# Ninety-six further TensorE products of other widths ahead of the sixth unit of a decoder step

## The chip, the cores and the metric

The kernel runs on one core of one Trainium2 chip. The metric is the device time of one execution in microseconds (us). Before the change it is 2180.24 us, the median of three runs that lie between 2179.7 and 2180.3.

## The reference, cut to what matters

The program is one inference step of a two-layer decoder (one attention/short-convolution layer, one gated-linear-attention/pooling layer, each with a SwiGLU feed-forward), for a prompt of 256 tokens and 8 decoding requests of one token each, so 264 tokens in all. What matters here is the first large projection of layer 0:

```
h = rms_norm(x, norm_mix[0])            # x: 264 tokens x 2048
z = h @ w_in_even                       # 2048 x 4608
zq, zk, zv, zb, zc, zh = split(z)
q = rope(rms_norm(zq)), k = rope(rms_norm(zk)), v = zv
y = concat([attention(q, k, v), zb * conv3(zc * zh)]) @ w_out_even
x = x + y;  x = x + (silu(h2 @ wg) * (h2 @ wu)) @ wd
```

All weights and activations are float32.

## The kernel before, in words

Activations lie transposed: features on the 128 partitions, the 264 tokens along the free axis. Every projection is cut into units. A unit is a block of 256 rows by 512 columns of a weight matrix. Each float32 operand is split into a high and a low part that are both stored in the reduced form fp32r: the weights into `whi` and `wlo`, the activations into `xh` and `xl` (`hh` and `hl` for later stages). A product is then hi·hi + hi·lo + lo·hi, accumulated in PSUM.

A unit goes through four engines. SyncE's queue loads it into `raw` (L503), ScalarE (ACT in the profile) writes `whi` (L475), VectorE (DVE) writes `wlo` (L488), TensorE (PE) multiplies. `raw`, `whi` and `wlo` are rings of four slots (`RING`), so ScalarE may split unit n only when TensorE has finished unit n-4 (`units_done`), and the load of a slot waits for `lo_done`. In TensorE's program a unit is the function `unit`: 16 products with `whi` (L604: for each of four column tiles two with `xh`, two with `xl`) and 8 with `wlo` (L610), 24 in all. Each has a stationary operand of 128 columns and 264 moving columns.

The layer-0 input projection is a loop `for u in range(EVEN_GROUPS * IN_UNITS)` of 72 units, nine groups of eight. Group 0 writes PSUM banks 0 to 3, group 1 banks 4 to 7. In group 0 each unit also waits for its own part of the activations (`xl_done`), which ScalarE (L1041) and VectorE (L1405) produce two chunks at a time; the unnormalised x times the gain is used, and the root-mean-square factor is applied when a group is taken out of PSUM. Its sum is formed on TensorE inside unit 8 (`norm_sum`, L637: two full float32 products of 132 moving columns). Between later units stand other small products: `qk_sum` (L653), the transposes `kv_T` (L661), attention (L679 to L700) and the decode attention (L712, L716). The output of every engine is in program order; only the semaphores tie them together.

The buffers `xh` and `xl` are called `xh_t` and `xl_t` in the code where they are seen as 8 pairs of chunks, each pair 576 columns apart, of which 528 are used.

Of the kernel before, what the change touches and what calls it, by code (L numbers as in the profile page):

```python
# [34 lines left out]
P = 128  # L35
# [14 lines left out]
COLS = 512  # L50
RING = 4
# [7 lines left out]
U_EVEN = 0  # L59
# [80 lines left out]
def decoder_step(nc, a, o):  # L140
# [6 lines left out]
    with ctx:  # L147
        def sem(name):
            return ctx.enter_context(nc.semaphore(name))
# [5 lines left out]
        def put(name, shape, at, dt=F32):  # L155
            size = 1
            for s in shape[1:]:
                size *= s
            size *= 2 if dt == BF16 else 4
            used[name] = (at, at + size)  # L160
            return nc.alloc_sbuf_tensor_at(name, shape, dt, offset=at)

        def after(name):
            return (used[name][1] + 31) // 32 * 32

        x = put("x", [P, KC, T], 1024)
        xh_t = put("xh", [P, KC // 2, PAIR], after("x"), F32R)
        xl_t = put("xl", [P, KC // 2, PAIR], after("xh"), F32R)
        xh, xl = ([z[:, c // 2, (c % 2) * T:(c % 2 + 1) * T] for c in range(KC)] for z in (xh_t, xl_t))
        raw = put("raw", [P, RING, 2 * COLS], after("xl"))  # L170
        whi = put("whi", [P, RING, 2 * COLS], after("raw"), F32R)
# [101 lines left out]
        ps = ctx.enter_context(nc.psum_tensor("ps", [P, 8, 512], F32))  # L273
# [6 lines left out]
        hi_done = sem("hi_done")  # L280
# [130 lines left out]
        def at_turn(eng, i, step, first):  # L411

            if i is None:
                return first
            return i * step + first if isinstance(i, int) else eng.snap(i * step + first)
# [172 lines left out]
        def _(pe):  # L588
# [4 lines left out]
            def unit(n, yhi, ylo, k0, bank, first, last, i=None, step=0, taken=None, single=False, inside=None):  # L593


                s = n % RING
                by_tile = single and last
                pe.wait_ge(lo_done if by_tile else hi_done, at_turn(pe, i, step, n + 1))

                def hi_part(t):  # L600
                    for m, r in enumerate((yhi, ylo)):
                        for kk in range(2):
                            c = kk * COLS + t * P
                            pe.matmul(ps[:, bank + t, 0:T], whi[:, s, c:c + P], r[k0 + kk],  # L604
                                      start=first and kk == 0 and m == 0, stop=False)

                def lo_part(t):
                    for kk in range(2):
                        c = kk * COLS + t * P
                        mm = pe.matmul(ps[:, bank + t, 0:T], wlo[:, s, c:c + P], yhi[k0 + kk],  # L610
                                       start=False, stop=last and kk == 1)
                    return mm

                for t in range(4):
                    if taken is not None and t < 3:
                        pe.wait_ge(evac_t, taken[0] + t)
                    if taken is not None and t == 3:
                        pe.wait_ge(evac_g, taken[1])
                    hi_part(t)
                    if t == 1 and inside is not None:  # L620
                        norm_sum(inside)
                    if by_tile:
                        mm = lo_part(t)
                        if t < 3:
                            mm.then_inc(tile_done, 1)
                if not by_tile:
                    pe.wait_ge(lo_done, at_turn(pe, i, step, n + 1))
                    for t in range(4):
                        mm = lo_part(t)
                mm.then_inc(units_done, 1)  # L630

            def norm_sum(m):

                pe.wait_ge(acc_sum, m + 1)
                if m == 0:
                    for k in range(2):
                        mm = pe.matmul(ps[:, k, T:T + T // 2], ones[:, :], acc4[:, 0, k * (T // 2):(k + 1) * (T // 2)], start=True, stop=True)  # L637
                else:
                    mm = pe.matmul(ps[:, 4, 0:T], ones[:, :], acc4[:, 0, :], start=True, stop=True)
                mm.then_inc(ss_done, 1)  # L640


            def qk_sum(q, n):

                pe.wait_ge(qsq, q + 1)
                if q == 0:
                    pe.wait_ge(std_done, 1)
                if q == 0:
                    pe.wait_ge(d_cst, 32)
                if q:  # L650
                    pe.wait_ge(qstd, q)
                for t in range(n):
                    mm = pe.matmul(ps[:, qbank(q) + t, 0:T], blk, sq4[:, t, :], start=True, stop=True)  # L653
                mm.then_inc(qss, 1)

            def kv_T():
                pe.wait_ge(qstd, 3)
                pe.wait_ge(evac_g, G_EVEN + 3)
                for q in range(2):
                    for p in range(2):  # L660
                        mm = pe.transpose(ps[:, 4, (2 * q + p) * P:(2 * q + p + 1) * P], vF[:, p, q * P:(q + 1) * P], ident)  # L661
                mm.then_inc(kv_ps, 1)
# [56 lines left out]
            def dec_probs_T():  # L719
                pe.wait_ge(pS_ok, 1)  # L720
                pe.transpose(ps[:, 6, 0:P], pS[:, 0:P], ident)
                pe.matmul(ps[:, 5, P:P + HD], by_half, dg[:, :], start=True, stop=True).then_inc(pTS_ps, 1)
# [13 lines left out]
                pe.transpose(ps[:, 5, 0:P], sT[:, :], ident).then_inc(oR_T, 1)  # L736


            for u in range(EVEN_GROUPS * IN_UNITS):
                g, j = divmod(u, IN_UNITS)  # L740
                if g == 0:
                    pe.wait_ge(xl_done, j + 1)
                if g == 2 and j == 0:
                    pe.wait_ge(qstd, 1)
                unit(U_EVEN + u, xh, xl, 2 * j, 4 if g == 1 else 0, j == 0, j == IN_UNITS - 1, single=True,
                     taken=(3 * g - 2, G_EVEN + g) if g > 2 and j == 0 else None, inside=0 if u == 8 else None)
                for q, n in enumerate((2, 2, 1)):
                    if u == (11, 17, 25)[q]:
                        qk_sum(q, n)
                if u == 30:  # L750
                    kv_T()
                i, at = divmod(u - ATT, 8)
                if 0 <= i < 4 and at == 0:
                    scores(i)
                if 0 <= i < 4 and at == 5:
                    probs_T(i)
                if 0 <= i < 4 and at == 6:
                    attend(i)
                if u == 64:
                    dec_scores()  # L760
                if u == 66:
                    dec_probs_T()
                if u == 67:
                    dec_attend()
                if u == 68:
                    dec_out_T()
# [198 lines left out]
            for q, (col, s0) in enumerate(zip(ODD_COLS, ODD_FIRST)):  # L965
                G = G_ODD + q
                units = IN_UNITS if col is not None else 2
                for j in range(units):
                    s = s0 + j
                    n = U_ODD + s  # L970
                    if col is None:

                        pe.wait_ge(lo_done, n + 1)
                        for k in range(0, 8, 2):
                            for m, r in enumerate((xh, xl)):
                                for kk in (k, k + 1):
                                    mm = pe.matmul(ps[0:96, 7, 0:T], by_rank(whi, n)[:, kk, 0:96], r[8 * j + kk],  # L977
                                                   start=j == kk == m == 0, stop=j == 1 and kk == 7 and m == 1)
# [1062 lines left out]
```

## Time and profile before

| | value |
|---|---|
| median of three runs | 2180.24 us (2179.7 to 2180.3) |
| profiled execution, first to last instruction | 2178.1 us |
| TensorE busy | 2173.1 us (100%), 18164 instructions |
| TensorE weight loads busy | 2154.9 us (99%), 18164 |
| VectorE busy | 1214.0 us (56%) |
| ScalarE busy | 944.5 us (43%) |
| DMA | 405.29 MB, 186 GB/s on average |
| granted TensorE clock | 1.000 |

The profile gives the span from the first instruction to the last as the time of the profiled execution; the runs' median is 2.1 us above it. "Busy" of TensorE is the union of its matmuls, which overlap: one matmul is recorded as 283 ns long although a new one starts much sooner. So TensorE's pace is read from the starts of rows, not from the durations.

### The profile page before, as it was taken

To read this page: it belongs to the slowest core of one execution; us is meant where nothing else is said; L and a number is where in the kernel's file an instruction comes from. 1 tells how busy PE (TensorE), PEld (TensorE's weight loads), DVE (VectorE), ACT (ScalarE), POOL (GpSimd) and SP (SyncE) were. 2 spreads that over 40 slices of the span, in tenths; PEclk is the share of its full clock that TensorE was granted. 3 is DMA by queue.
4 is the path that set the end of the run, shared out by engine and by line. 5 is a ranking of instruction groups with operands and counts; after the bars stand their busy time and mean duration, and the time that the engine had idled before them with its cause. 6 is when DMAs were issued, how large, how long until landed. Compare 5 with 4: busy or idle time off the path is not lost.

```text
span 2178.1 us, 43527 instructions
## 1 busy us (share of the span) xinstructions
PE 2173.1 (100%) x18164; PEld 2154.9 (99%) x18164; DVE 1214.0 (56%) x1298; ACT 944.5 (43%) x1057; POOL 23.4 (1%) x35
## 2 busy tenths in 40 slices
PE   9999999999999999999999999999999999999999
PEld 9999999999999999999999999999999999999999
DVE  7777655555555555454465675565555555544443
ACT  7545445434443443443354444453443343433332
POOL 0001000000000000000000010000000000000000
PEclk9999999999999999999999999999999999999999
DMA  7665565565555655556564675556556566555664
GB/s 250 207 204 155 166 194 183 170 197 183 180 182 177 185 182 183 183 176 192 184 215 152 203 239 186 183 171 195 184 179 183 178 184 183 176 190 194 194 192 128
DMA packets 218331, 405.29 MB, mean 186 GB/s; under 512 B 15600, under 2 KB 29680, under 8 KB 218064
## 3 DMA queue, kind: packets, MB, share of 16 engines
q1 hardware_dynamic: 201952, 385.22, 56.8%
q10 hardware_dynamic: 16272, 18.52, 2.6%
q8 instruction: 83, 1.36, 0.2%
q14 instruction: 24, 0.20, 0.0%
HBM read 395.83 MB, written 9.93 MB: 186 GB/s over the span
## 4 chain that ended last, share of the span: by engine, by line
PE 99%; DVE 0%; issue 0%; ACT 0%; POOL 0%; DVEq 0%; ACTq 0%; POOLq 0%
PE ps L604 64%; PE ps L610 32%; PE ps L941 0%; PE ps L679 0%; PE ps L700 0%; PE ps L591 0%; PE ps L689 0%; PE ps L879 0%; PE ps L900 0%; PE ps L896 0%; PE ps L931 0%; PE ps L977 0%; PE ps L921 0%; DVE wlo L488 0%; PE ps L653 0%; PE ps L960 0%
## 5 line engine op out<-in xcount | busy, mean ns | idle before, releaser
L488 DVE TENSOR_TENSOR wlo<-raw,whi 128x1024 fp32r<-128x1024 f32 (+1 forms) x729 | 883.3, 1225 | 787.9 <-ACT whi L475 786.8
L475 ACT ACTIVATE whi<-raw 128x1024 fp32r<-128x1024 f32 (+1 forms) x729 | 760.5, 1055 | 893.9 <-PE ps L610 873.6
L604 PE MATMUL ps<-xh,whi 128*128 128x264 f32 x3904 | 793.2, 284 | 0.1
L604 PE MATMUL ps<-xl,whi 128*128 128x264 f32 x3904 | 787.0, 283 | 0.0
L604 PEld LDWEIGHTS ps<-xh,whi 128*128 128x128 f32 x3904 | 599.8, 188 | 6.2 <-issue 4.5
L604 PEld LDWEIGHTS ps<-xl,whi 128*128 128x128 f32 x3904 | 599.2, 188 | 0.0
L610 PE MATMUL ps<-xh,wlo 128*128 128x264 f32 x3904 | 556.5, 283 | 0.0
L610 PEld LDWEIGHTS ps<-xh,wlo 128*128 128x128 f32 x3904 | 504.5, 188 | 0.0
L604 PE MATMUL ps<-hh,whi 128*128 128x264 f32 x1920 | 387.2, 283 | 0.0
L604 PE MATMUL ps<-hl,whi 128*128 128x264 f32 x1920 | 387.2, 283 | 0.0
L604 PEld LDWEIGHTS ps<-hh,whi 128*128 128x128 f32 x1920 | 294.4, 188 | 0.1
L604 PEld LDWEIGHTS ps<-hl,whi 128*128 128x128 f32 x1920 | 294.4, 188 | 0.0
L610 PE MATMUL ps<-hh,wlo 128*128 128x264 f32 x1920 | 270.1, 283 | 0.0
L610 PEld LDWEIGHTS ps<-hh,wlo 128*128 128x128 f32 x1920 | 246.6, 188 | 0.0
L1214 ACT ACTIVATE hh<-ubuf 128x1056 f32 (+1 forms) x22 | 23.9, 1087 | 101.8 <-DVE ubuf L1695 101.8
L1211 ACT ACTIVATE gbuf<-gbuf 128x1056 f32<-128x1056 f32 x22 | 23.9, 1087 | 65.9 <-DVE gbuf L1688 65.9
L1698 DVE TENSOR_TENSOR hl<-ubuf,hh 128x1056 f32 (+1 forms) x22 | 27.7, 1259 | 29.7 <-ACT hh L1214 29.7
L1054 ACT ACTIVATE xh<-x,vec 128x264 fp32r<-128x264 f32 x48 | 20.8, 505 | 36.7 <-DVE x L1658 36.7
L1690 DVE TENSOR_TENSOR ubuf<-ps,rstd 128x1056 f32<-128x1056 f32 x22 | 27.7, 1258 | 12.2 <-PE ps L610 12.2
L1688 DVE TENSOR_TENSOR gbuf<-ps,rstd 128x1056 f32<-128x1056 f32 x22 | 27.7, 1257 | 11.2 <-PE ps L610 11.2
L1413 DVE SCALAR_TENSOR_TENSOR xl<-x,vec,xh 128x264 fp32r<-128x264 f32 x48 | 20.5, 489 | 21.6 <-ACT xh L1054 21.6
L1695 DVE TENSOR_TENSOR ubuf<-ubuf,gbuf 128x1056 f32<-128x1056 f32 x22 | 27.7, 1259 | 3.8 <-DVE ubuf L1690 2.5
(243 smaller groups left out, 518.6 us busy)
## 6 DMA issues: line engine op xcount, KB each, us to landing
raw<-in_w_gate SPq DMA_DIRECT2D x176, 512.0 KB, 4.2
raw<-in_w_up SPq DMA_DIRECT2D x176, 512.0 KB, 4.2
raw<-in_w_down SPq DMA_DIRECT2D x176, 512.0 KB, 3.7
raw<-in_w_in_even SPq DMA_DIRECT2D x71, 512.0 KB, 4.4
raw<-in_w_in_odd SPq DMA_DIRECT2D x66, 512.0 KB, 4.3
raw<-in_w_out_odd SPq DMA_DIRECT2D x32, 512.0 KB, 4.3
raw<-in_w_out_even SPq DMA_DIRECT2D x16, 512.0 KB, 4.4
raw<-in_w_out_even SPq DMA_DIRECT2D x32, 256.0 KB, 4.1
```

The lines of the kernel that those rows point to most:

```text
L475: ins = act.activation(dst, src, ACT.Copy)
L488: ins = dve.tensor_tensor(dst, src, hi.bitcast(F32), ALU.subtract)
L604: pe.matmul(ps[:, bank + t, 0:T], whi[:, s, c:c + P], r[k0 + kk], start=first and kk == 0 and m == 0, stop=False)
L610: mm = pe.matmul(ps[:, bank + t, 0:T], wlo[:, s, c:c + P], yhi[k0 + kk], start=False, stop=last and kk == 1)
L1054: ins = act.activation(xh[c0 + t], x[:, c0 + t, :], ACT.Copy, scale=vec[:, base + c0 + t:base + c0 + t + 1])
L1211: act.activation(gbuf[:, :, :], gbuf[:, :, :], ACT.Silu).then_inc(silu_done, 1)
L1214: act.activation(dst, by_two(ubuf[:, :, :]), ACT.Copy).then_inc(hh_done, 1)
L1413: ins = dve.scalar_tensor_tensor(xl[c], x[:, c, :], vec[:, base + c:base + c + 1], xh[c].bitcast(F32), ALU.mult, ALU.subtract)
L1688: dve.tensor_tensor(gbuf[:, :, :], ps[:, 0:4, 0:T], scale, ALU.mult).then_inc(evac_g, 1)
L1690: dve.tensor_tensor(ubuf[:, :, :], ps[:, 4:8, 0:T], scale, ALU.mult).then_inc(evac_g, 1)
L1695: dve.tensor_tensor(ubuf[:, :, :], ubuf[:, :, :], gbuf[:, :, :], ALU.mult).then_inc(h_ready, 1)
L1698: dve.tensor_tensor(hl[:, at, :, :], by_two(ubuf[:, :, :]), hh[:, at, :, :].bitcast(F32), ALU.subtract).then_inc(hid_done, 1)
```

## The change

In TensorE's program, ahead of unit 5 (the sixth) of the input projection, TensorE waits for `whi` of that unit and then issues 96 products whose results nothing reads. They go to PSUM banks 5 and 6 (banks 4 to 7 are first written by group 1, from unit 8). The function `some` issues six products per call: the stationary operand is a slice of `whi` in the slot of unit 5, the moving one a slice of `xh_t` or `xl_t`. The last six have them exchanged: a slice of `xh_t` stands, 512 columns of `whi` move.

```
+            def widths(n_slot):
+
+                def some(moving, cols=P, same=False, count=6, outs=None):
+                    for k in range(count):
+                        c = 0 if same else k * P
+                        m = moving if not isinstance(moving, list) else moving[k % len(moving)]
+                        n = m.shape[-1]
+                        out = ps[0:cols, 5 + k % 2, 0:n] if outs is None else outs
+                        pe.matmul(out, whi[:, n_slot, c:c + cols], m, start=True, stop=True)
+
+                for n in (128, 256, 264, 384, 400, 512):
+                    some(xh_t[:, 0, 0:n])
+                some(xh_t[:, 0, 32:288])
+                some(xh_t[:, 0, 16:272])
+                some(xh_t[:, 0, 8:264])
+                some(xh_t[:, 0, 0:264], cols=64)
+                some(xh_t[:, 0, 0:256], cols=32)
+                some(xh_t[:, 0, 0:264], same=True)
+                some([xh_t[:, 0, 0:400], xh_t[:, 1, 0:264]])
+                some([xh_t[:, 0, 0:264], xh_t[:, 1, 0:264]])
+                some([xh_t[:, 0, 0:256], xl_t[:, 1, 0:256]])
+                for k in range(6):
+                    pe.matmul(ps[:, 5 + k % 2, 0:COLS], xh_t[:, k // 4, k % 4 * P:(k % 4 + 1) * P], whi[:, n_slot, 0:COLS],
+                              start=True, stop=True)
...
                 if g == 2 and j == 0:
                     pe.wait_ge(qstd, 1)
+                if u == 5:
+                    pe.wait_ge(hi_done, U_EVEN + u + 1)
+                    widths((U_EVEN + u) % RING)
                 unit(U_EVEN + u, xh, xl, 2 * j, 4 if g == 1 else 0, j == 0, j == IN_UNITS - 1, single=True,
```

TensorE's program around the place, as a difference: unit 4 ends with its eight `wlo` products, and the new products (L747) follow. `128x384` is the number of output partitions (stationary columns) by moving columns.

```order
 L610 MATMUL ps<-xh,wlo 128x264 x8
+L747 MATMUL ps<-xh,whi 128x128 x6
+L747 MATMUL ps<-xh,whi 128x256 x6
+L747 MATMUL ps<-xh,whi 128x264 x6
+L747 MATMUL ps<-xh,whi 128x384 x6
+L747 MATMUL ps<-xh,whi 128x400 x6
+L747 MATMUL ps<-xh,whi 128x512 x6
+L747 MATMUL ps<-xh,whi 128x256 x18
+L747 MATMUL ps<-xh,whi 64x264 x6
+L747 MATMUL ps<-xh,whi 32x256 x6
```

Only TensorE's program has gained rows here; the programs of the other engines have the same rows as before.

The end of the new block, where unit 5 (L604) begins:

```order
+L747 MATMUL ps<-xh,whi 128x256
+L747 MATMUL ps<-xl,whi 128x256
+L761 MATMUL ps<-whi,xh 128x512 x6
 L604 MATMUL ps<-xh,whi 128x264 x2
 L604 MATMUL ps<-xl,whi 128x264 x2
```

Unit 5 and all that stands behind it on TensorE is moved back by these 96 rows; nothing else has changed its order.

## Rows read from the trace of the kernel before

**Rows 1.** The page: busy us, share, instructions; then the chain that ended last.
```profile
PE 2173.1 (100%) x18164; PEld 2154.9 (99%) x18164; DVE 1214.0 (56%) x1298; ACT 944.5 (43%) x1057; POOL 23.4 (1%) x35
...
PEclk9999999999999999999999999999999999999999
...
PE 99%; DVE 0%; issue 0%; ACT 0%; POOL 0%; DVEq 0%; ACTq 0%; POOLq 0%
```

**Rows 2.** Waits of TensorE: who waited, us in total, times, longest.
```profile
PE ps L854 <- DVE ubuf L1859: 1.3, 1, 1.3
PE ps L591 <- POOL ones L1929: 1.0, 1, 1.0
```

**Rows 3.** Weight loads of units 3 to 5: start us, length us, line, shape, count.
```profile
15.36 0.31 PEld L604 LDWEIGHTS ps<-xh,whi 128*128 128x128 f32 x2
...
17.28 1.03 PEld L610 LDWEIGHTS ps<-xh,wlo 128*128 128x128 f32 x8
18.24 0.31 PEld L604 LDWEIGHTS ps<-xh,whi 128*128 128x128 f32 x2
...
21.14 0.30 PEld L604 LDWEIGHTS ps<-xh,whi 128*128 128x128 f32 x2
```

**Rows 4.** Stretch from unit 5 to the last product: PE, PEld, DVE, ACT, POOL, clock, DMA.
```profile
21.14:2175.50 2154.36, 2152.96 (x18023) 2134.92 (x18021) 1201.23 (x1278) 929.25 (x1034) 22.84 (x28) 1.00 0.59 185
```

**Rows 5.** Timeline of ACT and DVE: what unit 5 waits for, and the splits ahead.
```profile
17.96 1.06 ACT L475 ACTIVATE whi<-raw 128x1024 fp32r<-128x1024 f32 x1 [0.61 <-DMA raw<-in_w_in_even]
...
26.18 2.94 ACT L475 ACTIVATE whi<-raw 128x1024 fp32r<-128x1024 f32 x3
...
20.19 0.89 DVE L1405 SCALAR_TENSOR_TENSOR xl<-x,vec,xh 128x264 fp32r<-128x264 f32 x2
...
26.04 0.90 DVE L1405 SCALAR_TENSOR_TENSOR xl<-x,vec,xh 128x264 fp32r<-128x264 f32 x2
```

**Rows 6.** Timeline of PE: products of 256 moving columns among those of 264.
```profile
1231.97 0.41 PE L921 MATMUL ps<-v,kdiag 72*128 72x256 f32 x2
1232.21 0.41 PE L604 MATMUL ps<-xh,whi 128*128 128x264 f32 x2
```

**Rows 7.** Timeline of PE: products of 96 stationary columns.
```profile
1121.51 0.40 PE L977 MATMUL ps<-xh,whi 128*96 128x264 f32 x2
1121.75 0.41 PE L977 MATMUL ps<-xl,whi 128*96 128x264 f32 x2
1122.00 0.29 PE L604 MATMUL ps<-xh,whi 128*128 128x264 f32 x1
```

**Rows 8.** Timeline of PE: full float32 products, two records each, of 132 and 264 columns.
```profile
30.93 0.61 PE L637 MATMUL ps<-sqs,ones 128*128 128x132 f32 x4
...
41.97 1.05 PE L653 MATMUL ps<-sqs,cst 128*128 128x264 f32 x4
```

**Rows 9.** PE by form, 30 to 43 us: count, busy us, mean ns of one.
```profile
L653 PE MATMUL ps<-sqs,cst 128*128 128x264 f32 x4 | 1.1, 386 | 0.0
L637 PE MATMUL ps<-sqs,ones 128*128 128x132 f32 x4 | 0.6, 276 | 0.0
```

**Rows 10.** Timeline of PE: products of 64 stationary columns, and the full-width ones around them.
```profile
215.66 1.00 PE L610 MATMUL ps<-xh,wlo 128*128 128x264 f32 x7
216.59 1.97 PE L712 MATMUL ps<-kcT,qd 128*64 128x128 f32 x32
218.38 0.40 PE L716 MATMUL ps<-ones,prod 128*64 128x1 f32 x8
218.71 0.52 PE L604 MATMUL ps<-xh,whi 128*128 128x264 f32 x2
219.07 0.28 PE L604 MATMUL ps<-xl,whi 128*128 128x264 f32 x1
```

**Rows 11.** Timeline of PE at unit 7 and at the fourth group.
```profile
26.29 0.88 PE L610 MATMUL ps<-xh,wlo 128*128 128x264 f32 x6
27.00 0.49 PE L604 MATMUL ps<-xh,whi 128*128 128x264 f32 x2
27.33 0.28 PE L604 MATMUL ps<-xl,whi 128*128 128x264 f32 x1
...
78.09 0.40 PE L610 MATMUL ps<-xh,wlo 128*128 128x264 f32 x2
78.60 0.48 PE L604 MATMUL ps<-xh,whi 128*128 128x264 f32 x2
```

**Rows 12.** Timeline of PE: the first products of the program (128 columns, full float32).
```profile
1.03 5.49 PE L591 MATMUL ps<-ones 128*128 128x128 f32 x24 [1.03 <-POOL ones L1929]
```

## The prediction

> **What bounds the kernel now.** I read the page first. The reader is to see that TensorE is busy 100% of the span, that the chain that ended last is 99% TensorE, and that the granted clock never leaves its upper level [rows 1]. The table of waits comes next: all that TensorE is recorded as waiting for is 2.3 us, of which 1.0 us lies before its first product [rows 2]. From unit 5's first weight load to the last product TensorE is busy 2152.96 of 2154.36 us [rows 4]. So no other engine paces it, and TensorE time that is inserted has next to nothing to hide in.
>
> The rate matters more than the busy time, since busy spans overlap. Unit 3 begins at 15.36 us and unit 4 at 18.24 us, 2.88 us for 24 products, so one every 120 ns [rows 3]. The eight `wlo` loads from 17.28 us to 18.24 us say the same, 0.96 us / 8.
>
> **The change part by part.** It removes nothing and adds nothing to the other engines or queues.
>
> *The two waits ahead of the block.* `xl_done` of unit 5 stands where it stood; it is fulfilled when VectorE's pair from 20.19 us ends at about 21.08. The added wait for `hi_done` is one that `unit` makes anyway; ScalarE wrote that `whi` by 19.02 us [rows 5]. Cost nothing: unit 5 began at 21.14 us [rows 3], and the block begins there.
>
> *Which price for which width.* I take the interval from one start to the next.
>
> - 264 moving columns: 120 ns [rows 3]. The new block has 27 of these: 6 in the row of widths, 6 with 64 stationary columns, 6 with `same`, 3 in the mixed 400/264 call, 6 in the 264/264 call. 27 x 120 = 3.24 us.
> - 256 moving columns: two of them take from 1231.97 to 1232.21 us, 240 ns, so again 120 ns, not less than 264 columns [rows 6]. There are 36: 6, 18 with shifted starts, 6 with 32 stationary columns, 6 in the `xh`/`xl` call. 36 x 120 = 4.32 us.
> - Stationary operand narrower: with 96 columns four products take from 1121.51 to 1122.00, 122 ns each by rows rounded to 10 ns [rows 7]. A shorter weight load gives nothing back there, so I use 120 ns for 64 and 32 too.
> - 128 moving columns, 6 of them: no row has an fp32r product this narrow. As 256 costs no less than 264, there seems to be a floor of 120 ns per product; 6 x 120 = 0.72 us. From below: full float32 records of 132 columns start (0.61 - 0.276)/3 = 0.111 us apart [rows 8, 9], and such a record streams its columns twice (132 columns 111 ns, 264 columns (1.05 - 0.386)/3 = 0.221 us). One pass of 128 columns would then be 54 ns. From above: the narrow product costs what a full float32 product of 132 columns does, two records, 222 ns. So 0.32 to 1.33 us.
> - Wider ones: the slope of rows 8 is (221 - 111)/(528 - 264) = 0.417 ns per column, which is the upper clock level, 2.4 GHz. Over that stands about 1 to 2 ns per record. So 384 columns are 162 ns, 400 are 169 ns, 512 are 216 ns. Counts: 6 of 384, 9 of 400 (6 and 3 in the mixed call), 12 of 512 (6 and the last 6 with operands exchanged). 0.97 + 1.52 + 2.59 = 5.08 us. The bound from above adds to each of the 27 the 8 ns by which a 264-column fp32r product exceeds its 112 ns: +0.22 us. If the 120 ns were in proportion to columns (0.4545 ns each) they would be 175, 182 and 233 ns: +0.40 us, but then 128 columns would be 58 ns (-0.37) and 256 columns 116 ns (-0.13). I take the floor because of rows 6.
>
> Sum: 3.24 + 4.32 + 0.72 + 5.08 = 13.36 us.
>
> *Changes of the stationary width.* Before the 64-column products at 216.59 us seven full ones start from 215.66 us; at 120 ns the next start would be 216.50, so the switch costs 0.09 us [rows 10]. Going back, the first full pair lasts from 218.71 to 219.07, 0.36 us for two instead of 0.24, so about 0.1 us. With 96 columns no such price is seen [rows 7]. The block has three switches: 128 to 64, 64 to 32, 32 to 128. I take 0.1 us each, 0.3 us; bounds 0 and 0.6 us. No row shows narrow products that all use the same columns of the array, as here; the 64-column rows alternate between two halves, so from above each could wait for its predecessor's drain, about 0.21 us as in the switch: 12 x 0.09 = 1.1 us more, which I hold unlikely because weight loads of one half are seen to run during that half's products.
>
> *Odd starts.* The shifts by 8, 16 and 32 columns I take at nothing: the odd chunk of each pair already begins at column 264, and the pace of rows 3 holds over both.
>
> *What the pause gives back.* TensorE reaches unit 5 some 13.7 us later, while the others go on until the ring is full. Unit 7 now loses 91 ns at its start: its first pair begins at 27.00 us and the next at 27.33, where 27.24 is due; it waited for the last `xl` pair, which ends at 26.94 us [rows 5, 11]. That 0.09 us goes. At 78.6 us TensorE stood some 0.26 us (two `wlo` starts from 78.09, next start due 78.33) for VectorE taking a PSUM tile [rows 11]; this depends on work behind TensorE, so it probably stays. After the block units 6, 7 and 8 are split already; unit 9's split waits for unit 5 as it did, which leaves it three units, 8.6 us, for about 2.3 us of splitting. Nothing is late next. I take -0.1 us, bounds 0 and -0.35.
>
> Net: 13.36 + 0.3 - 0.1 = 13.6 us. The profiled span would go from 2178.1 to 2191.7 us. The runs' median is 2.1 us above that span, and what lies around the span does not change: 2180.24 + 13.6 = 2193.8 us.
>
> **A rule of the skill against the rows.** The fp32r product of 264 columns takes 120 ns in rows 3 and that of 256 the same in rows 6. The Trainium skill (TensorE: Matmul & The Clock Gate, section Back-to-back issue gap) gives N/2.4 + 2.5 ns for warm products, which is 112.5 ns at 264, 109 ns at 256 and 56 ns at 128. The trace does not agree at 264 and 256. By that page the sum would be 12.4 us instead of 13.36, an estimate. Its slope is that of rows 8, and above 288 columns it says the same as the sum.
>
> **The rivals.**
>
> *A. Narrow products cost more than the floor.* The six of 128 columns take a full float32 product's 222 ns, +0.6 us, and the 12 with narrow stationary operands drain one by one, +1.1 us. For it: no row shows either case. Against it: rows 7 and the 64-column rows 10 run at a steady pace. With both 2195.5 us, with the first alone 2194.4.
>
> *B. No floor.* Each product costs its columns at 2.4 GHz plus 2 to 3 ns wherever it is not tied to accumulation or to alternating operands as in `unit`. Then 36 x 109 + 27 x 112 + 6 x 56 + 5.08 = 12.4 us, with switches and give-back 12.6, so 2192.8 us. For it: the full float32 records pace at 111 ns with a 128-column weight load each. Against it: rows 6, products of 256 columns that alternate banks and do not accumulate, yet take 120 ns.
>
> *C. The clock falls.* Over the narrow products of the block the granted clock could fall to its lower level, 1.2 GHz. The program's first products, 128 columns in full float32, show the price of that level: (5.49 - 0.43)/23 = 0.22 us per record [rows 12] against 0.111 in rows 8. The whole block at that level would cost about 11 to 13 us more, 2206 us; one microsecond of it about 0.5 us. Against it: the clock is full through 2 us of 64-column and one-column products [rows 4, 10].
>
> *D. Not slower: the block falls into waiting.* From 20 to 35 us VectorE and ScalarE are nearly full, and TensorE reads data as it is made. Were TensorE paced by them, the block would only fill its waits. The mechanism would have to absorb at least 9.2 us of 13.6 to come within 0.2% (4.4 us) of before. The place is units 5 to 12; the price it offers is the 0.09 us of unit 7 plus perhaps 0.26 us at 78 us. Over all the span from unit 5 on TensorE is idle 1.4 us [rows 4]. Even with everything absorbed it would be 2191.9 us. The same end is reached if the products, whose results are unused, are not executed at all: then 2180.2 us. A gain below 2180 would need the lead to remove more than 13.6 us of waits; there are none such.
>
> **How the numbers follow.** The additive forecast has 0.70 (floor, 2193.3 to 2194.3). A has 0.12, B 0.12, C 0.03, D 0.03. The predicted time is 2193.8 us. The lowest sum with all low bounds is B with no switch cost and all waits gone: 12.4 - 0.35 = 12.0 us, 2192.3. The highest without the clock is 13.36 + 0.6 + 0.6 + 1.1 + 0.4, about 16 us, 2196.3, but these do not all come together; A with both is 2195.5. Runs of one kernel lie within 0.3 us of each other. The range is 2192.2 to 2195.6 us. A measurement of this kernel can tell about 0.2%, 4.4 us, from no change; the forecast, A, B and C are all beyond it. Slower 0.965, same 0.03, faster 0.005.
>
> **What the changed profile would show.** The 96 new products stand between unit 4 and unit 5, beginning at 21.1 us, and unit 5 begins at about 34.8 us. Starts are 120 ns apart for every width up to 264, 162 for 384, 169 for 400, 216 for 512; a gap of 0.1 us stands at each change of the stationary width. The clock row stays at its upper level. Unit 7 starts without its 91 ns. From unit 5 to the end the trace has the same length as before to 0.3 us. I am wrong in the floor if 256 and 128 columns start closer than 120 ns, wrong in the width rule if 128 columns take over 200 ns or the narrow stationary ones more than 130 ns, and wrong in the whole if unit 5 begins late but the end does not move with it.

## The result and the profile after

The changed kernel takes 2193.61 us (median of 3 runs, 2193.51 to 2194.09) against 2180.24 us: 13.37 us more, ratio 1.0062 with a 95% interval of 1.0043 to 1.0082. The profiled execution spans 2191.4 us against 2178.1, 13.3 us more. The forecast was 2193.8 us, +13.6.

The page of the changed kernel, the lines that answer to [rows 1]:

```profile
PE 2185.3 (100%) x18260; PEld 2166.6 (99%) x18260; DVE 1213.3 (55%) x1298; ACT 944.3 (43%) x1057; POOL 23.5 (1%) x35
...
PEclk9999999999999999999999999999999999999999
...
PE ps L604 64%; PE ps L610 32%; PE ps L747 1%; PE ps L969 0%; PE ps L679 0%; PE ps L700 0%; PE ps L689 0%; PE ps L907 0%; PE ps L928 0%; PE ps L924 0%; DMA raw<-in_w_in_even 0%; PE ps L959 0%; PE ps L1005 0%; PE ps L949 0%; DVE wlo L488 0%; PE ps L653 0%
```

TensorE has 96 instructions more, and the new line L747 has joined the chain that ended last, with 1%. DVE and ACT have the same counts.

The total is right to 0.2 us, but the profile shows that two of its terms were off by some 0.3 us each, and cancelled. A timeline row merges like products that follow each other: start, length from the first start to the last end, shape, count. The pace is (length - length of one)/(count - 1); the length of one is in the rows by form. Rows of the changed kernel's new block, each from inside one group:

```profile
21.00 0.72 PE L747 MATMUL ps<-xh,whi 128*128 128x128 f32 x5
...
23.24 1.05 PE L747 MATMUL ps<-xh,whi 128*128 128x384 f32 x5
...
24.31 1.06 PE L747 MATMUL ps<-xh,whi 128*128 128x400 f32 x5
...
25.44 1.32 PE L747 MATMUL ps<-xh,whi 128*128 128x512 f32 x5
...
33.44 1.32 PE L761 MATMUL ps<-whi,xh 128*128 128x512 f32 x5
...
34.60 0.40 PE L604 MATMUL ps<-xh,whi 128*128 128x264 f32 x2
```

One product of these is recorded as 276, 338, 341, 394 and 393 ns long. So 128 columns start 111 ns apart, 384 columns 178, 400 columns 180, 512 columns 231 to 232. The block begins at 20.94 us and unit 5 at 34.60, 13.66 us. Compared unit by unit, the changed program is 0.30 us ahead of before's in units 1 to 4, 13.36 us behind in unit 5, 13.27 us behind from unit 8, and 13.27 to 13.30 us behind in every unit after that, up to the last, the 728th. Nothing is paid back later and nothing is added later. The 0.30 us of lead has nothing to do with the block (experiment 6); the block's own price is 13.57 us, 13.66 less 0.09.

The 0.09 us given back lies at unit 7, which answers to [rows 11]: its pair starts at 40.36 us and the next at 40.60, 0.24 us for two, where before took 0.33.

```profile
40.36 0.40 PE L604 MATMUL ps<-xh,whi 128*128 128x264 f32 x2
40.60 0.40 PE L604 MATMUL ps<-xl,whi 128*128 128x264 f32 x2
```

The other 0.26 us wait, for VectorE at a PSUM tile, is still there, 13.3 us later (two `wlo` starts from 91.36, the next start at 91.87 instead of 91.60).

```profile
91.36 0.40 PE L610 MATMUL ps<-xh,wlo 128*128 128x264 f32 x2
91.87 0.48 PE L604 MATMUL ps<-xh,whi 128*128 128x264 f32 x2
```

### The profile page after: what moved, and what is told of

The parts are those of the page before. It is cut to its first block, busy times and chain, and to the rows that moved or that the text cites. A ratio compares the mean times of both kernels' runs of the same rounds, so it can differ in the third digit from the quotient of the medians.

```text
span 2191.4 us, 43719 instructions
## 1 busy us (share of the span) xinstructions
PE 2185.3 (100%) x18260; PEld 2166.6 (99%) x18260; DVE 1213.3 (55%) x1298; ACT 944.3 (43%) x1057; POOL 23.5 (1%) x35
## 4 chain that ended last, share of the span: by engine, by line
PE 99%; DVE 0%; DMA 0%; ACT 0%; issue 0%; ACTq 0%; DVEq 0%
PE ps L604 64%; PE ps L610 32%; PE ps L747 1%; PE ps L969 0%; PE ps L679 0%; PE ps L700 0%; PE ps L689 0%; PE ps L907 0%; PE ps L928 0%; PE ps L924 0%; DMA raw<-in_w_in_even 0%; PE ps L959 0%; PE ps L1005 0%; PE ps L949 0%; DVE wlo L488 0%; PE ps L653 0%
## 5 line engine op out<-in xcount | busy, mean ns | idle before, releaser
L604 PE MATMUL ps<-xh,whi 128*128 128x264 f32 x3904 | 794.7, 284 | 1.1 <-ACT whi L475 1.0
L604 PE MATMUL ps<-xl,whi 128*128 128x264 f32 x3904 | 788.8, 283 | 0.0
L604 PEld LDWEIGHTS ps<-xh,whi 128*128 128x128 f32 x3904 | 599.6, 188 | 7.4 <-issue 4.5
L604 PEld LDWEIGHTS ps<-xl,whi 128*128 128x128 f32 x3904 | 598.8, 188 | 0.0
L604 PE MATMUL ps<-hh,whi 128*128 128x264 f32 x1920 | 387.5, 283 | 0.0
L604 PE MATMUL ps<-hl,whi 128*128 128x264 f32 x1920 | 387.4, 283 | 0.0
L604 PEld LDWEIGHTS ps<-hh,whi 128*128 128x128 f32 x1920 | 294.3, 188 | 0.1
L604 PEld LDWEIGHTS ps<-hl,whi 128*128 128x128 f32 x1920 | 294.3, 188 | 0.0
```

## The experiments

Experiments 1 to 4, 7 and 8 put other products in the place of the 96, experiment 5 moves them, 6 leaves them out, and 9 changes the products of the kernel before. Each is compared with the kernel before run on the same chip, so that the time of "before" differs a little from one to the next. Experiments 4, 5 and 9 have four runs each, the others one. The code is cut to what matters.

**1. The law of the moving columns.** Edit, in place of the calls of `some`:

```
for n in (64, 96, 128, 160, 192, 224, 240, 256, 264, 272, 288, 320, 352, 384, 400, 448, 480, 512):
    for k in range(16):
        pe.matmul(ps[:, 5 + k % 2, 0:n], whi[:, n_slot, k % 4 * P:k % 4 * P + P], xh_t[:, 0, 0:n], start=True, stop=True)
```

> In place of the 96 products stand 18 groups of 16 fp32r products, 128 stationary columns, of 64, 96, 128, 160, 192, 224, 240, 256, 264, 272, 288, 320, 352, 384, 400, 448, 480 and 512 moving columns. Theory A (the prediction's: a floor of 120 ns, above it 0.417 ns per column plus 2 ns): starts 120 ns apart from 64 to 272 columns, 135 at 320, 162 at 384, 202 at 480, 216 at 512. Theory B (read from the changed kernel's trace: fp32r streams at about 0.45 ns per column, over a floor of about 112 ns set by the 128-column weight load): 112 ns from 64 to 240 columns, 116 at 256, 120 at 264, 123 at 272, 130 at 288, 145 at 320, 174 at 384, 181 at 400, 217 at 480, 231 at 512. The time is no test: A gives +40.7 us over the kernel before, B +41.3.

Measured 2226.89 us against 2179.87. Rows of its timeline, from inside the groups of 96, 240, 256, 264, 384, 400 and 512 columns:

```profile
23.14 1.73 PE L745 MATMUL ps<-xh,whi 128*128 128x96 f32 x14
...
37.13 1.73 PE L745 MATMUL ps<-xh,whi 128*128 128x240 f32 x14
...
38.93 1.84 PE L745 MATMUL ps<-xh,whi 128*128 128x256 f32 x14
...
40.73 1.96 PE L745 MATMUL ps<-xh,whi 128*128 128x264 f32 x15
...
51.71 2.76 PE L745 MATMUL ps<-xh,whi 128*128 128x384 f32 x15
...
54.49 2.86 PE L745 MATMUL ps<-xh,whi 128*128 128x400 f32 x15
...
64.19 3.60 PE L745 MATMUL ps<-xh,whi 128*128 128x512 f32 x15
```

With 276, 274, 282, 282, 334, 341 and 392 ns for one, the starts are 112, 112, 120, 120, 173, 180 and 229 ns apart. That is theory B in the main: a floor of 112 ns up to 240 columns, above it 0.45 to 0.46 ns per column. 256 columns by this should take 116 ns and show 116 to 121, the second half of the group 120 throughout, which is why 256 and 264 looked like one floor in [rows 6]. What adds these 3 to 4 ns is open. At the full clock the floor was seen at 64, 96 and 240 columns; the groups of 160 and 192 ran wholly at the lower clock, 213 ns apart. Theory A's 162 and 216 ns at 384 and 512 columns are refuted.

The time is 47.0 us over before, not 41.3. Of the 5.7 us, 4.9 are the clock: the groups of 128, 160, 192 and 224 columns took 3.06, 3.44, 3.44 and 2.15 us instead of 1.79 each. Another 0.4 us came late, at unit 371, where TensorE stood for ScalarE's `whi` at 1149.9 us, which it does not do in the changed kernel; the rest is of the size by which starts vary (experiment 6). The windows of the groups of 64 and 96 columns, of the passage inside the group of 128, of the next 10 us, and of what follows:

```profile
21.30:24.80 3.50, 3.50 (x34) 3.50 (x33) 3.23 (x5) 3.50 (x7) 0.00 (x0) 1.00 1.02 345
24.80:25.50 0.70, 0.70 (x7) 0.70 (x7) 0.70 (x1) 0.70 (x2) 0.00 (x0) 0.81 1.02 389
25.50:35.70 10.20, 10.20 (x51) 10.20 (x51) 5.92 (x8) 1.50 (x2) 0.00 (x0) 0.51 0.41 119
35.70:40.00 4.30, 4.30 (x40) 4.30 (x39) 0.00 (x0) 0.00 (x0) 0.00 (x0) 1.00 0.00 0
```

The granted clock, the column after POOL, falls to 0.5, the lower level of 1.2 GHz, for some 10 us and rises again while TensorE is busy all the time. 51 records in 10.2 us is one per 200 ns. The records that lie wholly in the stretch start 213 to 214 ns apart. So rival C of the prediction is real as a mechanism, although the change itself did not meet it.

**2. Is the floor the weight load, and what does a change of stationary width cost?** Groups of 16 with fewer stationary columns, then full float32 products of 64 and 32 stationary columns; in shorthand, `run(moving, stationary)` for a group of fp32r products and `full` for one of full float32:

```
for cols in (128, 96, 64, 32): run(64, cols)
for cols in (128, 96, 64, 32): run(128, cols)
for cols in (128, 64, 32): run(512, cols)
run(264); full(64, on one half); run(264); full(64, on alternating halves); run(264); full(32, on four quarters); run(264)
```

> In place of the 96 products stand groups of 16: fp32r of 64 and of 128 moving columns with 128, 96, 64 and 32 stationary ones; of 512 moving with 128, 64, 32; of 264; then full float32 products of 128 moving columns with 64 stationary ones on one half of the output partitions, with 64 on alternating halves, with 32 on four quarters in turn, fp32r groups of 264 between them. If the floor under narrow products is the weight load, it goes down with the stationary columns: at 64 moving columns 112, 86, 59, 32 ns or so (27 ns per 32 columns, as the lengths 188 and 161 ns of the loads of 128 and 96 columns say). If it is a floor of the product itself, all eight groups pace at 112 ns. The prediction's price of 0.1 us per change of stationary width: none for 64 columns on one half if the price belongs to using the halves apart; 0.1 us into and out of the alternating groups. At 512 moving columns 231 ns whatever the stationary width, unless the reading of weights slows the reading of the moving operand, then less with 32.

Measured 2216.13 us against 2179.87. Its timeline, for 64 moving columns with 128, 96, 64 and 32 stationary ones, 128 moving with 64 stationary, and 512 with 32:

```profile
21.87 1.62 PE L745 MATMUL ps<-xh,whi 128*128 128x64 f32 x13
...
23.61 1.27 PE L745 MATMUL ps<-xh,whi 128*96 128x64 f32 x13
...
24.91 0.86 PE L745 MATMUL ps<-xh,whi 128*64 128x64 f32 x12
...
25.80 0.58 PE L745 MATMUL ps<-xh,whi 128*32 128x64 f32 x13
...
29.55 0.94 PE L745 MATMUL ps<-xh,whi 128*64 128x128 f32 x13
...
38.96 3.64 PE L745 MATMUL ps<-xh,whi 128*32 128x512 f32 x15
```

With 277, 250, 223, 196, 222 and 394 ns for one: 112, 85, 58, 32, 60 and 232 ns. The floor is the weight load, 27 ns per 32 stationary columns, and with 64 stationary columns the 128 moving ones come down to their own 60 ns (0.46 per column). An fp32r product thus takes the longer of 0.45 ns per moving column and some 5 ns plus 0.83 ns per stationary column, to within 4 ns. At 512 columns the stationary width changes nothing, so the weight reads do not slow the moving ones.

None of the fp32r groups pays 0.1 us for a change of stationary width; the most is 0.05 us, where 512 moving columns on 128 stationary ones follow 32. The full float32 ones do pay, even on one half only: the last of the fp32r products before them starts at 44.26 us and the first of them at 44.47, 0.21 us where 0.12 is due.

```profile
43.65 0.89 PE L745 MATMUL ps<-xh,whi 128*128 128x264 f32 x6
44.47 3.71 PE L759 MATMUL ps<-xh,whi 128*64 128x128 f32 x32
```

My guess that the price belongs to using the halves apart is refuted: the change comes at the same price, 0.14 us ahead of the group and 0.20 us behind it, on one half, on alternating halves and on four quarters, and the block has no such products. What the layout does change is the pace: the 32 records of a group take 3.63 us on one half, 1.90 us on alternating halves and 1.02 us on four quarters. The kernel before adds that full float32 products of 128 stationary columns cost next to nothing to change to: from the first of the four records of 132 columns in [rows 8] to the second product behind them are 0.57 us, against 4 x 0.111 + 0.12 = 0.56.

**3. Does the 0.45 ns belong to fp32r?** The same bytes read as float32 and as bf16 (`.bitcast(F32)`, `.bitcast(BF16)` on both operands), groups of 16.

> In place of the 96 products stand groups of 16 of the same bytes read as other types: full float32 of 128, 264, 400 and 512 moving columns, bf16 of 64, 128, 264, 400 and 512, and fp32r of 264. If 0.45 ns per column belongs to fp32r alone (a 4-byte operand streamed once per product), bf16 paces at 0.417 ns per column plus 2: 112 ns at 264, 169 at 400, 216 at 512, and full float32 records at twice that: 109, 222, 335, 428 ns. If it belongs to the place (two operands read side by side, or these buffers), bf16 and float32 show 0.45 too: 120, 180, 231 and 116, 240, 360, 462 ns.

Measured 2226.55 us against 2179.87. Full float32 of 264 columns, then bf16 of 64, 128, 264 and 400:

```profile
25.07 7.06 PE L743 MATMUL ps<-xh,whi 128*128 128x264 f32 x31
...
56.53 0.54 PE L743 MATMUL ps<-xh,whi 128*128 128x64 bf16 x13
56.97 0.94 PE L743 MATMUL ps<-xh,whi 128*128 128x128 bf16 x14
57.92 1.85 PE L743 MATMUL ps<-xh,whi 128*128 128x264 bf16 x15
59.78 2.53 PE L743 MATMUL ps<-xh,whi 128*128 128x400 bf16 x14
```

With 386, 193, 219, 276 and 333 ns for one: 222 ns per float32 record and 29, 56, 112 and 169 ns. The slope of 0.417 ns per column that I took from [rows 8] holds for bf16 and full float32, not for fp32r. This is the point where the formula N/2.4 + 2.5 for a warm clock of the Trainium skill (TensorE: Matmul & The Clock Gate, section Back-to-back issue gap), which the page gives for the gap of a product by itself, agrees with the trace of a stream of weight loads and products: it gives 29.2, 55.8, 112.5 and 169.2 ns for bf16. For fp32r the measurement decides against it.

**4. Only the unit's own form.** 96 products of 264 columns in place of the block.

```
for k in range(96):
    pe.matmul(ps[:, 5 + k % 2, 0:T], whi[:, n_slot, k % 4 * P:k % 4 * P + P], xh_t[:, 0, 0:T], start=True, stop=True)
```

> In place of the 96 products of many widths stand 96 of the unit's own form, 128 stationary and 264 moving columns. At 120 ns each both theories give 11.52 us for the block and, with 0.09 us of unit 7's wait gone, +11.4 us: 2191.7 us. If the changed kernel's cost came from anything but the products' own pace (a lasting slowdown behind them, lost lead), this one would differ from that by more than 0.5 us.

Measured 2191.62 us, ratio 1.0053 (1.0037 to 1.0070), against 2179.93: +11.7 us. In the trace the last product is 11.46 us later than before's, but that figure holds a lead of 0.30 us in units 1 to 4 as in the changed kernel. The block itself takes 11.76 us, from 21.01 to 32.77, not 11.52, and begins 0.08 us late. It is due at 20.93 us and waits for the `xl` pair of unit 5, which ends at 20.96; its first interval is then 227 ns, the others 121 on average. So the 0.3 us over the forecast are real here, and part of it is a wait that the changed kernel, whose pair ended at 20.71 us, just missed.

**5. The same block ahead of unit 40.** Edit: `if u == 5` becomes `if u == 40`.

> The same 96 products stand ahead of unit 40 (the first unit of group 5) instead of unit 5. Theory: TensorE is the only bound everywhere, so the place does not matter: the block takes 13.66 us there, unit 7 keeps its 0.09 us wait, and the time is that of the changed kernel plus 0.1 us, 2193.7 us. Rival: early in the program VectorE, ScalarE and the DMA queue are behind, and 13 us of lead at unit 5 paid back part of the cost; then this one is slower than the changed kernel by that part, half a microsecond or more.

Measured 2193.59 us, ratio 1.0062 (1.0045 to 1.0079). That is 13.66 us over before on the same chip, where the changed kernel is 13.37 over its own before. The difference is below the half microsecond of the rival and of the size by which starts vary. So the place does not matter, of the two tried; an early lead pays nothing back beyond unit 7's 0.09 us, which is too small for these runs to show. In the trace unit 39 is level with before's to 0.06 us and units 40 and later are 13.60 to 13.63 us behind. The rival that the slow start of the other engines covers part of the block is refuted.

**6. The wait alone.** `widths` returns at once.

> Only the added wait stands ahead of unit 5, no product. Both theories: no change from the kernel before (2180.2 us, within 0.2%). The trace also shows whether the start of the program varies from run to run: the changed kernel's unit 1 began 0.30 us earlier than before's with the same code ahead of it. If that is chance, this run shows either one or something between; if it comes from the changed program, this one, with before's program but for a wait, shows before's 9.7 us.

Measured 2179.89 us against 2179.87, no change. Its unit 1 begins at 9.30 us, earlier than in both others (9.72 before, 9.42 after). So the start of a profiled execution varies by some tenths, whichever program runs. What varies is how long the first products go at half pace; the row that answers to [rows 12] in the changed kernel, and the first pair of unit 0 there and in the kernel before:

```profile
1.03 4.39 PE L591 MATMUL ps<-ones 128*128 128x128 f32 x24 [1.03 <-POOL ones L1957]
6.46 0.48 PE L604 MATMUL ps<-xh,whi 128*128 128x264 f32 x2 [1.03 <-ACT whi L475]
...
6.38 0.78 PE L604 MATMUL ps<-xh,whi 128*128 128x264 f32 x2
```

The 24 records take 4.39 us here and 5.49 in before. After the first two they start 213 ns apart and, in the changed kernel, 112 ns apart from the 15th on; in before the slow pace lasts into unit 0, whose first three intervals are 359, 220 and 220 ns against 195, 121 and 117. Unit 0 begins 0.08 us later in the changed kernel and takes 0.38 us less, which is the lead of 0.30 us. It is a difference of executions. That the slow pace is the lower clock is read from the pace alone: the clock column of the windows shows 1.00 there.

Not all of such a lead lasts. This run is 0.42 us ahead of before in units 1 to 4 and only 0.16 us at the end: unit 5 is due at 20.82 us and begins at 20.99, behind the `xl` pair that ends at 20.94.

**7. Where does the 0.45 ns come from?** Groups of 16, 264 moving columns, with the reads changed: one column repeated, every second column, 32 rows, and bf16 on the upper halves of the 4-byte words. `wt` and `mr` are the stationary and moving operands in fp32r, `wp` and `mb` the same bytes as packed bf16, `ws` the upper halves.

```
run(wt, mr[:, 0:264])
run(wt, mr[:, 0:1].broadcast_to([P, 264]))
run(wt, mr[:, 0:528:2])
run(wt, mr[:, 0:264], rows=32)
run(wt, mr[:, 0:264])
run(ws, mb[:, 0:264])          # bf16, stationary operand at a step of 4 bytes
run(wp, mb[:, 1:528:2])        # bf16, moving operand at a step of 4 bytes
run(ws, mb[:, 1:528:2])
for k in range(16):           # fp32r and bf16, alternating two by two
    w, m = ((wt, mr[:, 0:264]), (ws, mb[:, 1:528:2]))[k // 2 % 2]
    pe.matmul(ps[:, 5 + k % 2, 0:264], w[k % 4], m, start=True, stop=True)
run(wt, mr[:, 0:264])
```

> In place of the 96 products stand groups of 16 with 264 moving columns, which ask where fp32r's 0.45 ns per column comes from: fp32r plain; fp32r with one column read 264 times; fp32r over every second column (8 bytes apart); fp32r on 32 rows; fp32r plain again; bf16 with the stationary operand read as the upper halves of the 4-byte words (a step of 4 bytes) and the moving one packed; bf16 with only the moving one so; with both so; fp32r and bf16 (both by upper halves) alternating two by two; fp32r plain. Theory R (the read of 4 bytes per column and partition is the limit): the repeated column paces at 112 ns, the spread one at more than 120, bf16 by upper halves of the moving operand at 120 or more. Theory P (fp32r's pass through the array has this pace whatever is read): all fp32r groups 120 ns, all bf16 groups 112.5 ns, the alternating group 116 ns on average if a change of type costs nothing.

Measured 2203.71 us against 2180.16. Plain, repeated, spread; then the three bf16 groups:

```profile
21.73 1.84 PE L750 MATMUL ps<-xh,whi 128*128 128x264 f32 x14
23.63 1.78 PE L750 MATMUL ps<-xh,whi 128*128 128x264 f32 x14
25.48 3.79 PE L750 MATMUL ps<-xh,whi 128*128 128x264 f32 x15
...
35.00 1.85 PE L750 MATMUL ps<-xh,whi 128*128 128x264 bf16 x15
36.93 1.79 PE L750 MATMUL ps<-xh,whi 128*128 128x264 bf16 x14
38.79 1.68 PE L750 MATMUL ps<-xh,whi 128*128 128x264 bf16 x13
```

Starts of 120 ns plain, 115 with one column repeated, 240 at a step of 8 bytes (there one record is 420 ns long, (3.79 - 0.42)/14); bf16 112.5 with only the stationary operand strided, 117 with the moving one strided, 117 with both. So the pace depends on the step at which the moving operand is read, 8 bytes giving twice the time of 4. Neither theory has it whole. Of the 7.5 ns between fp32r and packed bf16, theory R's read explains some 5: fp32r loses them with one column repeated, and bf16 takes on 4.5 of them at the same 4-byte step. The last 3 ns stay with fp32r (117 against 120, 112.5 against 115), and what makes them is open.

With 32 rows the group paces as with 128, at 122 ns on average, but going over to it costs 0.21 us (the last interval ahead of it is 344 ns instead of 240, its first 227 instead of 120), and going back, at the lower clock, 0.29 us (347 and 386 ns instead of 220 each). So fp32r can pay for a change of the part of the array that it uses, by rows; by stationary columns it did not in experiment 2. The alternating group takes 1.96 us, from 40.34 to 42.30, where 8 x 120 + 8 x 117 ns is 1.90: some 8 ns for each change of type.

The clock fell here too, inside the group that had 32 rows, 1.9 us behind the end of the 240 ns group, and stayed low over most of the plain one behind it. The windows of those three groups:

```profile
25.30:29.10 3.80, 3.80 (x17) 3.05 (x16) 3.77 (x5) 2.16 (x3) 0.00 (x0) 1.00 0.67 207
29.20:31.40 2.20, 2.20 (x17) 2.07 (x16) 2.13 (x4) 0.00 (x0) 0.00 (x0) 0.92 0.14 47
31.50:33.90 2.40, 2.40 (x12) 2.39 (x12) 0.48 (x1) 0.00 (x0) 0.00 (x0) 0.50 0.32 38
```

**8. Narrow products alone.** 48 of 128 columns, then 16 of 264.

> In place of the 96 products stand 48 fp32r products of 128 moving and 128 stationary columns in a row, then 16 of 264 moving. In the run with 64, 96 and then 128 moving columns the granted clock fell to its lower level during the 128s and stayed there for 10.2 us. If a row of narrow products that wait on weight loads is enough for that, the clock falls here too, the pace goes from 112 to 213 ns, and the time is the block at 112 and 120 ns (5.4 + 1.9 us, 2187.1 us) plus up to 5 us. If it took the still narrower ones of 64 and 96, all 48 pace at 112 ns: 2187.1 us. The changed kernel's six of 128 columns are in both cases too few.

Measured 2187.28 us against 2180.16: no fall. The granted clock is 1.00 throughout, 49 records in 5.4 us:

```profile
21.00:26.40 5.40, 5.40 (x49) 5.38 (x49) 4.73 (x7) 5.40 (x9) 0.00 (x0) 1.00 0.93 316
```

What made the clock fall in experiment 1, where groups of 64 and 96 columns stood ahead of those of 128, stays open. Narrow products ahead are not enough either: in experiment 2 eight groups of 64 and 128 moving columns, 9.6 us of them, ran at the full clock.

```profile
21.70:31.30 9.60, 9.60 (x130) 9.60 (x129) 9.50 (x12) 5.33 (x8) 0.00 (x0) 1.00 0.61 210
```

**9. A use for it: bf16 for the correction products.** These variants drop low bits of the corrections; how much accuracy that costs is not measured here. The kernel without the block, but with the correction products in bf16. First only the type of the reads changes (low 16 bits of both operands are dropped from the `wlo` products; in the second also from `whi` times the low activations):

```
+def upper(z):
+    return z.bitcast(BF16)[:, 1::2]
...
-mm = pe.matmul(ps[:, bank + t, 0:T], wlo[:, s, c:c + P], yhi[k0 + kk], ...
+mm = pe.matmul(ps[:, bank + t, 0:T], upper(wlo[:, s, c:c + P]), upper(yhi[k0 + kk]), ...
```

> The kernel before, without the block; in every unit the eight products with wlo read the upper 16 bits of each word of wlo and of the high activations as bf16 (the low 16 bits of both operands of this correction term are dropped). If bf16 by upper halves paces at 112.5 ns where fp32r takes 120: 728 units x 8 x 7.5 ns = 43.7 us less, 2136.5 us. Rival: the step of 4 bytes costs bf16 its pace, or each change of type costs TensorE; then 2180 us or more.

> As e8_lo_bf16, and the eight products per unit of whi with the low activations too: 16 of 24 products are bf16 by upper halves, only high times high is fp32r. 728 x 16 x 7.5 ns = 87.4 us less, 2092.8 us, if a change of type is free; VectorE needs 1.2 us and ScalarE 1.1 us for a unit that then takes 2.76 us, so neither becomes the bound. Rival: changes of type every two products cost some ns each (8 per unit; 5 ns would take back 29 us), or the strided read does.

Measured 2198.00 us, ratio 1.0081 (1.0064 to 1.0097), and 2207.93 us, ratio 1.0126 (1.0109 to 1.0143). The forecasts of 2136.5 and 2092.8 us fall, and both rivals that the expectations name, the strided read and the price of a change of type, hold. The forecasts took 112.5 ns for a moving operand with a 4-byte step, which experiment 7 then showed to be 117, so a unit saves only 3 ns per product; and each change of type costs. In the steady part a unit of the first takes 2907 ns instead of 2880: 8 products save 3 ns each, so the two changes cost about 50 ns together. The second has eight changes per unit and takes 2920 ns.

Then the low activations are stored as packed bf16, and each unit runs its products type by type:

```
-xh, xl = ... for z in (xh_t, xl_t)
+xh, xl = ... for z in (xh_t, xl_t[:, :, :].bitcast(BF16))      # the same for hh, hl
 unit: for t in range(4): hi_part(t, 0)                         # whi x high, fp32r
       for t in range(4): hi_part(t, 1)                         # upper(whi) x low, bf16 packed
       for t in range(4): lo_part(t)                            # upper(wlo) x upper(high), bf16
```

> No block. The low parts of the activations (xl, hl) are stored as packed bf16, and each unit runs its 8 high-times-high products (fp32r) first, then 8 of low activations with the upper halves of whi, then 8 of the upper halves of wlo and of the high activations. From the groups measured: fp32r 120 ns, bf16 with a packed moving operand 112.5, bf16 with one read 4 bytes apart 117. A unit is then 8 x 120 + 8 x 112.5 + 8 x 117 = 2796 ns instead of 2880, plus the two changes of type, which cost 49 ns per unit in e8_lo_bf16 (17.9 us slower over 728 units where 24 ns per unit less stood in the sum). 35 ns less per unit, 25 us in all: 2155 us. Rival: the change of type costs more where whi is read by both types in one unit, or VectorE, whose results gate the first units of each stage, comes late with the new order; then 2180 us or more.

Measured 2143.63 us, ratio 0.9833 (0.9817 to 0.9849) to the kernel before: 36.4 us faster, more than the 25 expected. One unit and the first products of the next in its timeline:

```profile
501.14 1.07 PE L608 MATMUL ps<-xl,whi 128*128 128x264 bf16 x8
502.05 1.11 PE L614 MATMUL ps<-xh,wlo 128*128 128x264 bf16 x8
502.91 1.22 PE L608 MATMUL ps<-xh,whi 128*128 128x264 f32 x8
503.97 0.85 PE L608 MATMUL ps<-xl,whi 128*128 128x264 bf16 x6
```

From 501.14 to 503.97 us a unit takes 2.83 us. The low group takes 0.91 us, the `wlo` group 0.86 and the fp32r group 1.06, by their starts. The sum of the groups is 2796 ns, so two changes of type cost some 30 ns in this order, not 50. Over 728 units these 18 to 20 ns are some 14 us, more than the additional 11. This variant changes two things against the second, the packing and the order; by the paces above, the packing saves 8 x 4.5 = 36 ns of a unit's 2920 and the order the other 57, an estimate that no run separates.

## Why the prediction was right, point by point

*What bounds the kernel.* Right, and shown: the block costs its own length at unit 5 and at unit 40 alike (13.66 and 13.64 us), and the delay stays within 0.03 us through all later units.

*The two waits ahead of the block.* Right for this execution: the `xl` pair ended 0.23 us before the block began. The margin is that small; in experiments 4 and 6, where it ended at 20.96 and 20.94 us, TensorE stood 0.08 and 0.17 us.

*264 and 256 moving columns at 120 ns.* Right as prices. 36 products of 256 columns took 4.32 us and 27 of 264 columns 3.27 us, by the starts in the trace; I had 4.32 and 3.24. The reason was wrong: there is no floor of 120 ns, as 240 columns take 112. 264 columns lie on the slope of 0.45 ns, 256 some 3 ns above it, for a reason that is open.

*128 columns.* The term was 0.72 us and measured 0.62. The floor is there, but it is that of the weight load, 112 ns with 128 stationary columns. The first of the six intervals is only 60 ns, and the first of the 256 columns behind them 172, so 0.05 us of the difference is only moved to the next term.

*Wider ones.* This term was mis-sized: 5.08 us, measured 5.46 us (384: 1.06, 400: 1.62, 512: 2.78). I carried the slope of full float32 records [rows 8] over to fp32r. I had weighed the other reading, 0.4545 ns per column with 175, 182 and 233 ns, and turned it down because of [rows 6]; it was the right one above 264 columns (177, 180 and 231).

*Changes of the stationary width.* This term was wrong: 0.3 us, measured none. The price in [rows 10] belongs to narrow full float32 products (experiment 2).

*Narrow stationary operands.* 119 and 120 ns for 64 and 32 columns, as taken: the moving columns set the pace there.

*What the pause gives back.* Right, 0.09 us at unit 7, and the 0.26 us at the fourth group stayed.

The block's 13.66 us are 0.30 more than my 13.36, and the 0.3 us for the switches is what stood in for them. That these two cancelled is luck. Had I not counted switches I would have said 2193.5, which would also be near; the total could not tell these cases apart, only the starts in the trace could. The remaining 0.2 us between 2193.8 and 2193.61 is of the size by which starts of executions vary.

*The rivals.* A: neither narrow case cost more. B: its 112 ns at 264 columns and 56 at 128 are what bf16 takes (experiment 3), not fp32r. C: the clock did not fall, though it did in experiments 1 and 7 with other products in this place. D: refuted by the result and by experiment 5. Two of its statements do not follow from its rows: 2193.8 less the 1.4 us of idle time is 2192.4, not 2191.9, and from 20 to 35 us ScalarE is busy 12.7 us of 15, so only VectorE, with 14.2, is nearly full.

## What to carry to other kernels

When one engine is busy all the time and the chain of waits is all its own, work added to it costs its own pace, at both of the places tried here; price it by start-to-start intervals of the same form and the same type, since a slope taken from another type was 8% off here. A right total does not confirm its terms: two errors of some 0.3 us cancelled, and only the starts group by group showed it. Corrections of a split product need not be in the type of the main product: packed bf16 with the products ordered by type gained 1.7%, while the same idea with the low activations left in 4-byte words lost 0.8 to 1.3%.

## What the runs showed of the hardware that I had not expected

- fp32r products follow 0.45 ns per moving column at the full clock (180 ns at 400, 229 to 232 at 512), bf16 ones 0.417; some 60% of the difference goes with the 4-byte step at which the moving operand is read (bf16 at that step takes 117 ns at 264 columns, packed 112.5, fp32r 120), and a step of 8 bytes doubles the time (240 ns).
- Below that, the weight load sets the pace: 112, 85, 58 and 32 ns with 128, 96, 64 and 32 stationary columns in fp32r. A bf16 product of 64 moving and 128 stationary columns takes 29 ns.
- Going from fp32r to bf16 or back costs TensorE 8 to 25 ns each time: 8 in the alternating group of experiment 7, 11, 15 and 25 in the three variants of experiment 9.
- A change to fp32r products of 32 rows costs 0.21 us (experiment 7), a change to 96, 64 or 32 stationary columns next to nothing (experiment 2).
- The granted clock fell to one half for 10 us, TensorE being busy without a gap, after 3.9 us of fp32r products of 64, 96 and 128 columns; it did not in 5.4 us of 128 columns alone, nor in 9.6 us of 64 and 128 columns with 128 to 32 stationary ones.
